# Turning the FFN hidden tile on TensorE instead of on VectorE and the DMA queues

## The chip, the cores and the metric

The kernel runs on one core of one Trainium2 chip. The metric is the device time of one execution in microseconds (us). Three executions of the kernel before gave 1161.88, 1162.03 and 1161.88 us, median 1161.88 us.

## What is computed

Four transformer layers run one after the other over 256 tokens of width 1024, in float32: two of a first block (an "even" and an "odd" mixer) and two of a second block (a hybrid mixer). Each layer is a mixer followed by a gated feed-forward network (FFN) with a hidden width of 2816. The change touches only the FFN:

```python
def swiglu(x, w_in, w_out):
    h = x @ w_in
    return (jax.nn.silu(h[..., :D_FF]) * h[..., D_FF:]) @ w_out

def swiglu_2(h, w_gate, w_up, w_down):
    return (jax.nn.silu(h @ w_gate) * (h @ w_up)) @ w_down

for layer in range(DEPTH):                       # DEPTH = 2, in each of the two blocks
    mix = ...                                    # even / odd / hybrid mixer
    x = layer_norm(ALPHA * x + mix, ...)
    x = layer_norm(ALPHA * x + swiglu(x, ffn_w_in[layer], ffn_w_out[layer]), ...)
```

The second product needs the hidden tile `silu(gate) * up` with the hidden index on the partitions, while the first product leaves it with the tokens there. So it has to be transposed between the two, and how that is done is the subject of this case.

## The kernel before

**Precision and weights.** Each float32 operand is split in two parts, a rounded `hi` and the rest `lo`, and each product is three matmuls, hi*hi, hi*lo(weights) and lo*hi (`three_passes`, L601 to L603). Weights come in units of 128 x 1024 numbers, through a ring of 12 slots (`N_W`). For each unit SyncE (SP) issues two loads of 256 KB (L530, L533) as soon as the unit 12 places earlier has been used, ScalarE (ACT) writes `w_hi` from `raw` (L1201), VectorE (DVE) writes `w_lo` (L1602), and TensorE (PE) does twelve matmuls of 128x512 with it. `raw` and `w_lo` share their memory.

**The FFN of a layer.** The hidden width is cut in NC = 11 chunks of 256 columns. A chunk takes four units, so 48 matmuls: tokens 0 to 127 (t = 0) and 128 to 255 (t = 1), each in a PSUM bank with 256 gate and 256 up columns. `first_chunks` runs chunks 0 and 1 with all of t = 0 ahead of t = 1; the nine others run in a hardware loop of three iterations with three chunks each (`pe.Fori`, `joint_chunk`). When a half is done, ACT computes the silu (L1503), DVE multiplies by the up part into `glu` (L2101). Then `down` runs the second product: 22 units over four PSUM banks. Each engine runs its own list of instructions in the order in which it is written, and semaphores tie them together.

**The turning of the hidden tile.** For each chunk DVE transposes `glu` in blocks of 32x32 into `turned` (`glu_turn`, L2107, two instructions). SP then issues four DMAs that carry blocks between partitions, `moved<-turned` (`move`, L550): these lie in SP's list between the loads of the weights, four chunks behind, and after the units 3, 7, 11 and 13 of the down projection (`MOVE_AFTER`). ACT splits `moved` into `h_hi` (`ffn_split`, L1510) and DVE into `h_lo` (L2116). As the 32-blocks come out in another order of the hidden index, `w_down` is loaded with its rows in that order: `"(k q i) n -> k i q n"`. SP's list is written out in full for all eleven chunks.

**Where TensorE already transposes.** In other places of the kernel PE transposes 128x128 blocks by a matmul against the identity matrix into PSUM: `turn_half` (L760), `turn_x` (L769), `turn_blocks` (L777), `turn_tile` (L784). In the rows they read `ps<-const,...`.

Of the kernel before, what the change touches and what calls it, by code (L numbers as in the profile page):

```python
# [5 lines left out]
ALU = mybir.AluOpType  # L6
ACT = mybir.ActivationFunctionType
AX_X = mybir.AxisListType.X
F32 = mybir.dt.float32
# [74 lines left out]
LOOP = 3  # L84


MOVE_AFTER = {3: NC - 4, 7: NC - 3, 11: NC - 2, 13: NC - 1}

# [78 lines left out]
def blocks_kernel(nc, a, out):  # L167
    ctx = ExitStack()
    with ctx:
# [37 lines left out]
        glu, _ = place("glu", [P, 2, NT, FC], F32)  # L207


        turned, _ = place("turned", [P, LOOP, 4, 2, NT, 32], F32)  # L210
        moved, _ = place("moved", [P, LOOP, 4, 2 * NT, 32], F32)
        assert top[0] <= nc.SBUF_PARTITION_SIZE_BYTES, top[0]
# [134 lines left out]
        def sem(name):  # L347
            return ctx.enter_context(nc.semaphore(name))
# [45 lines left out]
        quads_in = sem("quads_in")  # L394
        moved_in = [sem(f"moved_in{r}") for r in range(LOOP)]
        o_conv, o_back, o_spread, o_scaled = stage("o_conv", 1, [1]), stage("o_back", NT, [1]), stage("o_spread", NT, [1]), stage("o_scaled", NT, [1])
# [33 lines left out]
        def w_down(l):  # L430
            return a["ffn_w_out"][l] if l < 2 else a["w_down_2"][l - 2]
# [27 lines left out]
        def level_view(ap, m):  # L459

            return ap.rearrange("p b (j s m) -> p (b j) s m", s=2, m=m)

        def moved_at(l, c):

            r = c % LOOP
            return 64 * (len(range(r, NC, LOOP)) * l + c // LOOP + 1)

# [56 lines left out]
        def _(sp):  # L524
# [15 lines left out]

            def move(l, c):

                r = c % LOOP
                sp.wait_ge(h_turned.sem, h_turned.at(l, c))
                if c >= LOOP:
                    sp.wait_ge(h_low.sem, h_low.at(l, c - LOOP))
                elif l > 0:
                    sp.wait_ge(h_low.sem, h_low.at(l - 1, NC - 1))
                for a in range(4):
                    sp.dma_start(moved[:, r, a, :, :].rearrange("p f j -> p (f j)"),  # L550
                                 turned[32 * a:32 * (a + 1), r, :, :, :, :].rearrange("p q b t j -> p q (b t j)")
                                 ).then_inc(moved_in[r], 16)

            def load_x(t, h):
# [5 lines left out]
            for l in every:  # L560

                win = w_in(l).rearrange("(k p) n -> k p n", p=P)
                for c, col in enumerate(COLS[l]):
                    for q in range(4):
                        load(Unit(U_A[l] + 4 * c + q), win[2 * q, :, col:col + CH], win[2 * q + 1, :, col:col + CH], False,
                             l > 0 or c > 0 or q >= HALVED, (lambda: load_x(1, 0)) if (l, c, q) == (0, 0, 0) else None)
                        if (l, c, q) == (0, 0, 1):
                            load_x(0, 1)
                            load_x(1, 1)
                        if (l, c, q) == (0, 0, 3):  # L570
                            for row, src in prow_rows:
                                sp.dma_start(prow[row:row + src.shape[0], :], src).then_inc(prow_in, 16)

                wo = w_out(l).rearrange("(k p) n -> k p n", p=P)
                for i, k in enumerate(out_order(l)):
                    load(Unit(U_B[l] + i), wo[k, :, 0:CH], wo[k, :, CH:D], False)

                for c in range(NC):
                    ffn_chunk(l, c, 0, U_C[l] + 4 * c)
                    if c >= 4:  # L580
                        move(l, c - 4)
                wd = w_down(l).rearrange("(k q i) n -> k i q n", q=4, i=32)
                for k in range(KF):
                    load(Unit(U_D[l] + k), wd[k, :, :, 0:CH], wd[k, :, :, CH:D], False)
                    if k in MOVE_AFTER:
                        move(l, MOVE_AFTER[k])
            for t in range(NT):
# [8 lines left out]
        def _(pe):  # L596
# [126 lines left out]
            def down(l):  # L723
# [4 lines left out]
                pe.wait_ge(glu_done, glu_at(l, NC - 2, 1))  # L728
                for k in range(joint):
                    if k % 2 == 0:  # L730
                        pe.wait_ge(h_low.sem, h_low.at(l, k // 2))
                    rows_unit(Unit(U_D[l] + k), h_hi[:, k, :], h_lo[:, k, :], k == 0, False, (0, 1)).then_inc(w_used, 1)
# [406 lines left out]


            for l in every:
                hook = {"even": even_hook, "odd": odd_hook, "hyb": hyb_hook(l)}[LAYERS[l]]
# [26 lines left out]

                first_chunks(l, "C", U_C[l], FFN_BANK, free_ffn, lambda c, q: None)  # L1170
                with pe.Fori(0, (NC - 2) // LOOP) as j:
                    for r in range(LOOP):
                        units = [Unit(U_C[l] + 4 * (2 + r) + q, j) for q in range(4)]
                        joint_chunk(units, j * LOOP + (2 + r), FFN_BANK[(2 + r) % LOOP], free_ffn, lambda c, q: None)

# [3 lines left out]
        def _(act):  # L1179
# [324 lines left out]

            def ffn_split(l, c, r, n):

                act.wait_ge(moved_in[r], n)
                dst = h_hi[:, :, :].rearrange("p (c b) (t a j) -> p c (b t) a j", b=2, t=NT, a=4)[:, c, :, :, :]
                src = moved[:, r, :, :, :].rearrange("p a f j -> p f a j")
                nc.scalar.activation(dst, src, ACT.Copy).then_inc(h_high.sem, 1)  # L1510

# [13 lines left out]
            for l in every:  # L1525
# [63 lines left out]
                feed(U_D[l] + KF - KD + N_W)  # L1589
# [4 lines left out]
        def _(dve):  # L1594
# [508 lines left out]

            def glu_turn(l, c, r, t):

                dve.wait_ge(glu_done, glu_at(l, c, t))
                ins = V.transpose(turned[:, r, :, :, t, :].rearrange("p q b j -> p b q j"), glu[:, FFN_BUF[r], t, :])  # L2107
                if t:
                    ins.then_inc(h_turned.sem, 1)

            def ffn_split(l, c, r):
                dve.wait_ge(h_high.sem, c + h_high.at(l, 0))
                hi, lo = (u[:, :, :].rearrange("p (c b) (t a j) -> p c (b t) a j", b=2, t=NT, a=4)[:, c, :, :, :]
                          for u in (h_hi, h_lo))
                src = moved[:, r, :, :, :].rearrange("p a f j -> p f a j")
                V.tensor_tensor(lo, src, hi.bitcast(F32), ALU.subtract).then_inc(h_low.sem, 1)  # L2116

# [13 lines left out]
            for l in every:  # L2131
# [24 lines left out]
                x_split(2 * l + 1, 1)  # L2156
                glu_turn(l, 0, 0, 0)
                feed(U_C[l] + N_W)
                glu_part(l, 1, 1, 0)
                glu_part(l, 0, 0, 1)  # L2160
                glu_turn(l, 1, 1, 0)
                glu_turn(l, 0, 0, 1)
                feed(U_C[l] + 4 + N_W)
                glu_part(l, 1, 1, 1)
                glu_turn(l, 1, 1, 1)
                feed(U_C[l] + 8 + N_W)
                with dve.Fori(0, (NC - 2) // LOOP) as j:
                    for r in range(LOOP):
                        ffn_split(l, j * LOOP + r, r)
                        for t in range(NT):  # L2170
                            glu_part(l, j * LOOP + (2 + r), (2 + r) % LOOP, t)
                        for t in range(NT):
                            glu_turn(l, j * LOOP + (2 + r), (2 + r) % LOOP, t)
                        for q in range(4):
                            low(Unit(U_C[l] + 4 * (2 + r) + N_W + q, j))
                fed[0] += 4 * (NC - 2)
                ffn_split(l, NC - 2, (NC - 2) % LOOP)
                feed(U_D[l] + 14)
                ffn_split(l, NC - 1, (NC - 1) % LOOP)
                feed(U_D[l] + KF - KD + N_W)  # L2180
# [85 lines left out]
```

## Time and profile before

| | us |
|---|---|
| median of three runs | 1161.88 |
| the profiled execution | 1161.88 |
| its span, first to last instruction | 1160.1 |
| TensorE matmuls busy | 1147.4 (99%) |
| VectorE busy | 779.3 (67%) |
| ScalarE busy | 604.6 (52%) |
| GpSimd busy | 46.5 (4%) |
| mean DMA rate over the span | 195 GB/s |

The profiled execution took 1161.88 us, its span 1160.1 us; the 1.8 us between them lie outside the first and the last instruction. Matmuls are pipelined: a matmul that reads as 0.39 us long starts 0.23 us after the one ahead of it. So a busy time of PE is no sum of work, and what a piece of work costs on PE is read from the distances between starts.

### The profile page before, as it was taken

What the parts mean: (1) busy time and instruction counts of PE and PEld (TensorE: products, weight loads), DVE (VectorE), ACT (ScalarE), POOL (GpSimd) and SP (SyncE); (2) the same over time, 40 slices, a digit from 0 to 9 for tenths busy, and PEclk for the clock granted to TensorE, in tenths of its full rate; (3) what the DMA queues carried; (4) which work ended last, traced back from release to release, by engine and by line L of the source; (5) the groups of instructions that cost most, each with busy time, mean ns of one, the idle gap of its engine ahead of it and who ended that gap; (6) DMA issues with size and microseconds to landing.
All of it is one profiled execution on the core that took longest, in us unless ns stands there. A gap on an engine that the chain in (4) does not pass through costs nothing.

```text
span 1160.1 us, 18219 instructions
## 1 busy us (share of the span) xinstructions
PE 1147.4 (99%) x6746; PEld 938.9 (81%) x6746; DVE 779.3 (67%) x1149; ACT 604.6 (52%) x896; POOL 46.5 (4%) x82
## 2 busy tenths in 40 slices
PE   8999999999999999999999999999999999999998
PEld 6887888888868888888778888888887778888886
DVE  5798666548897865554778777566466877865641
ACT  5555544425964554443556665445356666654530
POOL 0200000000001000000100100000010011000000
PEclk9999999999999999999999999999999999999999
DMA  9756876745734687664575169777548514877650
GB/s 328 252 169 195 277 217 217 218 147 180 254 93 145 203 271 218 217 208 158 166 238 155 33 195 296 218 214 224 163 147 272 164 56 145 275 222 219 211 171 36
DMA packets 186440, 225.82 MB, mean 195 GB/s; under 512 B 15954, under 2 KB 130298, under 8 KB 186369
## 3 DMA queue, kind: packets, MB, share of 16 engines
q1 hardware_dynamic: 181184, 213.07, 58.2%
q10 hardware_dynamic: 4896, 11.58, 3.1%
q8 instruction: 44, 0.72, 0.3%
q0 software_dynamic: 288, 0.23, 0.1%
q14 instruction: 28, 0.22, 0.1%
HBM read 212.22 MB, written 1.06 MB: 184 GB/s over the span
## 4 chain that ended last, share of the span: by engine, by line
PE 49%; DVE 2%; issue 0%; ACT 0%; POOL 0%; POOLq 0%; DVEq 0%; ACTq 0%
PE ps L601 15%; PE ps L603 14%; PE ps L602 14%; DVE w_lo L1602 1%; PE ps L973 1%; PE ps L769 1%; PE ps L1056 1%; PE ps L1031 1%; PE ps L777 0%; PE ps L1003 0%; PE ps L784 0%; PE ps L1023 0%; PE ps L1020 0%; DVE nbuf L1922 0%; PE ps L1002 0%
## 5 line engine op out<-in xcount | busy, mean ns | idle before, releaser
L1602 DVE TENSOR_TENSOR w_lo<-raw,w_hi 128x1024 fp32r<-128x1024 f32 x377 | 445.4, 1216 | 122.2 <-ACT w_hi L1201 119.1
L1201 ACT ACTIVATE w_hi<-raw 128x1024 fp32r<-128x1024 f32 x377 | 383.3, 1056 | 153.0 <-DMA raw<-w_down 35.2
L601 PE MATMUL ps<-w_hi,a_hi 128*128 128x512 f32 x1039 | 409.1, 394 | 2.2 <-DVE w_lo L1602 1.1
L603 PE MATMUL ps<-w_hi,a_lo 128*128 128x512 f32 x1039 | 404.8, 390 | 0.0
L602 PE MATMUL ps<-w_lo,a_hi 128*128 128x512 f32 x1039 | 404.5, 389 | 0.0
L601 PEld LDWEIGHTS ps<-w_hi,a_hi 128*128 128x128 f32 x1039 | 195.0, 188 | 44.7 <-DVE w_lo L1602 2.1
L603 PEld LDWEIGHTS ps<-w_hi,a_lo 128*128 128x128 f32 x1039 | 195.0, 188 | 41.2
L602 PEld LDWEIGHTS ps<-w_lo,a_hi 128*128 128x128 f32 x1039 | 195.2, 188 | 39.1
L601 PE MATMUL ps<-w_hi,h_hi 128*128 128x512 f32 x480 | 188.3, 392 | 0.5 <-DVE h_lo L2092 0.4
L603 PE MATMUL ps<-w_hi,h_lo 128*128 128x512 f32 x480 | 186.9, 389 | 0.0
L602 PE MATMUL ps<-w_lo,h_hi 128*128 128x512 f32 x480 | 186.9, 389 | 0.0
L2101 DVE TENSOR_TENSOR glu<-silu,ps 128x256 f32<-128x256 f32 x88 | 36.8, 420 | 120.2 <-ACT silu L1503 120.2
L1503 ACT ACTIVATE silu<-ps 128x256 f32<-128x256 f32 x88 | 33.7, 384 | 157.3 <-PE ps L603 157.2
L601 PEld LDWEIGHTS ps<-w_hi,h_hi 128*128 128x128 f32 x480 | 90.1, 188 | 19.9 <-DVE h_lo L2092 0.9
L603 PEld LDWEIGHTS ps<-w_hi,h_lo 128*128 128x128 f32 x480 | 90.1, 188 | 18.8
L602 PEld LDWEIGHTS ps<-w_lo,h_hi 128*128 128x128 f32 x480 | 90.1, 188 | 18.3
L2207 POOL TENSOR_SCALAR stat<-stat 128x1 f32<-128x1 f32 (+1 forms) x26 | 14.7, 566 | 678.6 <-DVE stat L1653 404.4
L1211 ACT ACTIVATE a_hi<-ps 128x512 fp32r<-128x512 f32 x28 | 15.3, 596 | 47.2 <-PE ps L769 47.1
L2107 DVE STREAM_TRANSPOSE turned<-glu 128x256 f32<-128x256 f32 x88 | 34.1, 422 | 0.1
L1510 ACT ACTIVATE h_hi<-moved 128x512 f32 (+1 forms) x44 | 27.5, 625 | 11.8 <-DMA moved<-turned 9.8
L2116 DVE TENSOR_TENSOR h_lo<-moved,h_hi 128x512 f32 (+1 forms) x44 | 30.2, 686 | 1.8 <-ACT h_hi L1510 1.5
L1627 DVE TENSOR_TENSOR a_lo<-ps,a_hi 128x512 fp32r<-128x512 f32 x28 | 18.1, 686 | 12.9 <-ACT a_hi L1211 12.9
(224 smaller groups left out, 675.7 us busy)
## 6 DMA issues: line engine op xcount, KB each, us to landing
raw<-ffn_w_in SPq DMA_DIRECT2D x176, 256.0 KB, 4.1
raw<-w_in SPq DMA_DIRECT2D x96, 256.0 KB, 3.7
raw<-ffn_w_out SPq DMA_DIRECT2D x88, 256.0 KB, 3.1
raw<-w_gate SPq DMA_DIRECT2D x88, 256.0 KB, 3.3
raw<-w_up SPq DMA_DIRECT2D x88, 256.0 KB, 4.0
raw<-w_down SPq DMA_DIRECT2D x88, 256.0 KB, 3.2
moved<-turned SPq DMA_DIRECT2D x176, 64.0 KB, 2.6
raw<-od_w_in SPq DMA_DIRECT2D x40, 256.0 KB, 3.8
```

The source lines that it names most:

```text
L601: nc.tensor.matmul(ps[:, bank, :], hi, wh, start=first, stop=False)
L602: nc.tensor.matmul(ps[:, bank, :], hi, wl, start=False, stop=False)
L603: return nc.tensor.matmul(ps[:, bank, :], lo, wh, start=False, stop=last)
L1201: nc.scalar.activation(w_hi[:, v.slot, :], raw[:, v.slot, :], ACT.Copy).then_inc(w_high, 1)
L1211: nc.scalar.activation(a_hi[:, 4 * h:4 * h + 4, P * t:P * (t + 1)], tb[:, h, :].rearrange("p (b n) -> p b n", b=4), ACT.Copy).then_inc(x_h ...
L1503: nc.scalar.activation(silu[:, FFN_BUF[r], t, :], ps[:, FFN_BANK[r][t], 0:FC], ACT.Silu).then_inc(silu_done, 1)
L1510: nc.scalar.activation(dst, src, ACT.Copy).then_inc(h_high.sem, 1)
L1602: V.tensor_tensor(w_lo[:, v.slot, :], raw[:, v.slot, :], w_hi[:, v.slot, :].bitcast(F32), ALU.subtract).then_inc(w_low, 1)
L1627: V.tensor_tensor(a_lo[:, part[0], part[1]], tb[:, h, :].rearrange("p (b n) -> p b n", b=4), a_hi[:, part[0], part[1]].bitcast(F32), ALU.s ...
L2101: V.tensor_tensor(glu[:, FFN_BUF[r], t, :], silu[:, FFN_BUF[r], t, :], ps[:, FFN_BANK[r][t], FC:2 * FC], ALU.mult).then_inc(glu_done, 1)
L2107: ins = V.transpose(turned[:, r, :, :, t, :].rearrange("p q b j -> p b q j"), glu[:, FFN_BUF[r], t, :])
L2116: V.tensor_tensor(lo, src, hi.bitcast(F32), ALU.subtract).then_inc(h_low.sem, 1)
```

## The change

PE transposes each chunk of the hidden tile itself: four transposes of 128x128 straight from `glu` into PSUM bank 4 (`turn_ffn`). They stand in PE's list after the second unit of the next chunk (for the last chunk after the second unit of the down projection). ACT and DVE split from PSUM. The buffers `turned` and `moved`, DVE's transposes and the four DMAs of each chunk are gone, `w_down` is loaded in its natural order of rows, and SP's loads of the chunks 2 to 10 stand in a hardware loop, as those of the other engines do.

```diff
@@ sync @@
-            def move(l, c):
-                r = c % LOOP
-                sp.wait_ge(h_turned.sem, h_turned.at(l, c))
...
-                for a in range(4):
-                    sp.dma_start(moved[:, r, a, :, :]..., turned[32 * a:32 * (a + 1), r, :, :, :, :]...
-                                 ).then_inc(moved_in[r], 16)
-                for c in range(NC):
+                for c in range(2):
                     ffn_chunk(l, c, 0, U_C[l] + 4 * c)
-                    if c >= 4:
-                        move(l, c - 4)
-                wd = w_down(l).rearrange("(k q i) n -> k i q n", q=4, i=32)
+                with sp.Fori(0, (NC - 2) // LOOP) as j:
+                    for r in range(LOOP):
+                        ffn_chunk(l, j * LOOP + (2 + r), j, U_C[l] + 4 * (2 + r))
+                wd = w_down(l).rearrange("(k p) n -> k p n", p=P)
                 for k in range(KF):
-                    load(Unit(U_D[l] + k), wd[k, :, :, 0:CH], wd[k, :, :, CH:D], False)
-                    if k in MOVE_AFTER:
-                        move(l, MOVE_AFTER[k])
+                    load(Unit(U_D[l] + k), wd[k, :, 0:CH], wd[k, :, CH:D], False)
@@ tensor @@
                 for k in range(joint):
+                    if k == 2:
+                        turn_ffn(l, NC - 1, FFN_BUF[(NC - 1) % LOOP])
...
+            def turn_ffn(l, c, buf):
+                pe.wait_ge(glu_done, glu_at(l, c, 1))
+                if not isinstance(c, int) or c > 0:
+                    pe.wait_ge(h_low.sem, c + h_low.at(l, 0) - 1)
+                for b in range(2):
+                    for t in range(NT):
+                        tr = nc.tensor.transpose(tb[:, 0, SEQ * b + P * t:SEQ * b + P * (t + 1)],
+                                                 glu[:, buf, t, P * b:P * (b + 1)], ident)
+                tr.then_inc(h_turned.sem, 1)
...
-                first_chunks(l, "C", U_C[l], FFN_BANK, free_ffn, lambda c, q: None)
+                first_chunks(l, "C", U_C[l], FFN_BANK, free_ffn, lambda c, q: turn_ffn(l, 0, 0) if (c, q) == (1, 1) else None)
...
-                        joint_chunk(units, j * LOOP + (2 + r), FFN_BANK[(2 + r) % LOOP], free_ffn, lambda c, q: None)
+                        before = FFN_BUF[(1 + r) % LOOP]
+                        joint_chunk(units, j * LOOP + (2 + r), FFN_BANK[(2 + r) % LOOP], free_ffn,
+                                    lambda c, q: turn_ffn(l, j * LOOP + (1 + r), before) if q == 1 else None)
@@ scalar @@
-            def ffn_split(l, c, r, n):
-                act.wait_ge(moved_in[r], n)
...
+            def ffn_split(l, c):
+                act.wait_ge(h_turned.sem, c + h_turned.at(l, 0))
+                dst = h_hi[:, :, :].rearrange("p (c b) n -> p c b n", b=2)[:, c, :, :]
+                nc.scalar.activation(dst, blocks(0), ACT.Copy).then_inc(h_high.sem, 1)
...
                 feed(U_C[l] + 4 + N_W)
+                ffn_split(l, 0)
                 silu_part(l, 1, 1, 1)
...
-                        ffn_split(l, j * LOOP + r, r, j * 64 + moved_at(l, r))
+                        ffn_split(l, j * LOOP + (1 + r))
...
-                ffn_split(l, NC - 2, (NC - 2) % LOOP, moved_at(l, NC - 2))
-                feed(U_D[l] + 14)
-                ffn_split(l, NC - 1, (NC - 1) % LOOP, moved_at(l, NC - 1))
+                ffn_split(l, NC - 1)
@@ vector @@
-            def glu_turn(l, c, r, t):
-                dve.wait_ge(glu_done, glu_at(l, c, t))
-                ins = V.transpose(turned[:, r, :, :, t, :]..., glu[:, FFN_BUF[r], t, :])
...
+                V.tensor_tensor(lo, blocks(0), hi.bitcast(F32), ALU.subtract).then_inc(h_low.sem, 1)
...
                 feed(U_C[l] + 4 + N_W)
+                ffn_split(l, 0)
                 glu_part(l, 1, 1, 1)
-                glu_turn(l, 1, 1, 1)
...
-                        ffn_split(l, j * LOOP + r, r)
+                        ffn_split(l, j * LOOP + (1 + r))
                         for t in range(NT):
                             glu_part(l, j * LOOP + (2 + r), (2 + r) % LOOP, t)
-                        for t in range(NT):
-                            glu_turn(l, j * LOOP + (2 + r), (2 + r) % LOOP, t)
```

On PE, in the looped chunks of the FFN, between the second and the third unit of a chunk, the kernel before has only the register step that sets up the third unit's wait:

```order
L602 MATMUL ps<-w_lo_50,a_hi_53 128x512
L603 MATMUL ps<-w_hi_49,a_lo_54 128x512
L628 REGISTER_ALU
L601 MATMUL ps<-w_hi_49,a_hi_53 128x512
L602 MATMUL ps<-w_lo_50,a_hi_53 128x512
```

In the changed kernel (its line numbers are other ones; L574 to L576 are the three passes, `const_59` holds the identity matrix) the same place reads:

```order
L575 MATMUL ps<-w_lo_50,a_hi_53 128x512
L576 MATMUL ps<-w_hi_49,a_lo_54 128x512
L1118 ISA
L1124 MATMUL ps<-const_59,glu_69 128x128 x4
L601 REGISTER_ALU
L574 MATMUL ps<-w_hi_49,a_hi_53 128x512
```

Four transposes and their wait came in; no matmul of the products moved or went away.

On DVE, at the start of a layer's FFN (chunks 0 and 1), the kernel before has the two multiplications that end chunk 0, two block transposes, four weight units, and then the last multiplication of chunk 1 and its transpose:

```order
L2101 TENSOR_TENSOR glu<-silu,ps 128x256 x2
L2107 STREAM_TRANSPOSE turned<-glu 128x2x4x32 x2
L1602 TENSOR_TENSOR w_lo<-raw,w_hi 128x1024 x4
L2101 TENSOR_TENSOR glu<-silu,ps 128x256
L2107 STREAM_TRANSPOSE turned<-glu 128x2x4x32
```

and the changed kernel (L2087 is the multiplication, L1588 the weight part, L2093 the split):

```order
L2087 TENSOR_TENSOR glu<-silu,ps 128x256 x2
L1588 TENSOR_TENSOR w_lo<-raw,w_hi 128x1024 x4
L2093 TENSOR_TENSOR h_lo<-ps,h_hi 128x512
L2087 TENSOR_TENSOR glu<-silu,ps 128x256
```

The split of chunk 0 now stands ahead of the last multiplication of chunk 1, and the transposes are gone.

On SP, in the loads of an FFN, the kernel before has plain loads and, from chunk 4 on, four moves of 64 KB each between the chunks:

```order
L530 DMA raw_51<-ffn_w_in 128x2x256
L533 DMA raw_51<-ffn_w_in 128x2x256
L550 DMA moved_71<-turned_70 128x1x128 x4
L530 DMA raw_51<-ffn_w_in 128x2x256
L533 DMA raw_51<-ffn_w_in 128x2x256
```

and the changed kernel, in its loop (L517 and L520 are the two halves of a unit):

```order
L554 UNCONDITIONAL_BRANCH
L554 ISA
L517 ISA
L517 DMA raw_51<-ffn_w_in 128x2x256
L520 ISA
L520 DMA raw_51<-ffn_w_in 128x2x256
```

Each load now has a small instruction ahead of it that sets its address from a register, and the moves are gone.

## Rows read from the trace of the kernel before

**Rows 1.** The page, part 1: busy time, share of the span, instructions.

```profile
PE 1147.4 (99%) x6746; PEld 938.9 (81%) x6746; DVE 779.3 (67%) x1149; ACT 604.6 (52%) x896; POOL 46.5 (4%) x82
```

**Rows 2.** Windows over the four FFN stages: us, busy time of each engine, PEclk, DMA, GB/s.

```profile
84.00:272.00 188.00, 187.41 (x834) 154.80 (x834) 122.22 (x152) 86.34 (x107) 6.49 (x6) 1.00 0.69 214
385.00:560.00 175.00, 175.00 (x778) 144.97 (x777) 110.17 (x137) 81.10 (x101) 5.39 (x6) 1.00 0.72 224
682.00:860.00 178.00, 178.00 (x795) 147.53 (x794) 109.30 (x134) 86.22 (x113) 2.47 (x6) 1.00 0.69 217
984.00:1156.00 172.00, 170.37 (x754) 140.82 (x752) 95.78 (x120) 76.81 (x100) 1.59 (x4) 1.00 0.61 188
```

**Rows 3.** Waits, engine PE: total us, times, longest.

```profile
PE ps L601 <- DVE w_lo L1602: 1.1, 2, 0.6
```

**Rows 4.** Timeline, PE, odd layer: start us, us, operation; one group of four.

```profile
292.71 0.39 PE L603 MATMUL ps<-w_hi,a_lo 128*128 128x512 f32 x1
292.95 0.60 PE L777 MATMUL ps<-const,o_d 128*128 128x128 f32 x4
...
293.61 0.40 PE L602 MATMUL ps<-w_lo,a_hi 128*128 128x512 f32 x1
...
295.24 0.40 PE L603 MATMUL ps<-w_hi,a_lo 128*128 128x512 f32 x1
```

**Rows 5.** Timeline, PE: a group of eight.

```profile
311.34 0.40 PE L603 MATMUL ps<-w_hi,a_lo 128*128 128x512 f32 x1
311.57 1.04 PE L777 MATMUL ps<-const,p_qk 128*128 128x128 f32 x8
...
312.68 0.39 PE L602 MATMUL ps<-w_lo,a_hi 128*128 128x512 f32 x1
```

**Rows 6.** One line, L777: duration ns min/median/max, first and last start.

```profile
L777 PE MATMUL ps<-const,p_qk x48: 270/272/273, 311.6 to 925.2; 128*128 128x128 f32 x48
```

**Rows 7.** The page, part 5, path of the hidden tile: busy us, mean ns, idle before.

```profile
L2107 DVE STREAM_TRANSPOSE turned<-glu 128x256 f32<-128x256 f32 x88 | 34.1, 422 | 0.1
L1510 ACT ACTIVATE h_hi<-moved 128x512 f32 (+1 forms) x44 | 27.5, 625 | 11.8 <-DMA moved<-turned 9.8
L2116 DVE TENSOR_TENSOR h_lo<-moved,h_hi 128x512 f32 (+1 forms) x44 | 30.2, 686 | 1.8 <-ACT h_hi L1510 1.5
```

**Rows 8.** Timeline, ACT, steady FFN chunks of the third layer.

```profile
750.07 0.38 ACT L1503 ACTIVATE silu<-ps 128x256 f32<-128x256 f32 x1 [3.84 <-PE ps L603]
...
756.76 0.62 ACT L1510 ACTIVATE h_hi<-moved 128x512 f32 x1
...
793.58 0.39 ACT L1503 ACTIVATE silu<-ps 128x256 f32<-128x256 f32 x1 [3.53 <-PE ps L603]
```

**Rows 9.** Timeline, DVE, the same chunks.

```profile
751.83 0.42 DVE L2101 TENSOR_TENSOR glu<-silu,ps 128x256 f32<-128x256 f32 x1 [0.83 <-ACT silu L1503]
```

**Rows 10.** Timeline, SP, the same chunks: DMA issues.

```profile
751.33 0.37 SPq L530 DMA_DIRECT2D raw<-w_gate  x1
751.74 0.47 SPq L533 DMA_DIRECT2D raw<-w_up  x1
752.31 2.49 SPq L550 DMA_DIRECT2D moved<-turned  x4
```

**Rows 11.** Timeline, ACT, first two FFN chunks of the third layer.

```profile
691.49 0.39 ACT L1503 ACTIVATE silu<-ps 128x256 f32<-128x256 f32 x1 [2.10 <-PE ps L603]
...
698.32 0.37 ACT L1503 ACTIVATE silu<-ps 128x256 f32<-128x256 f32 x1
```

**Rows 12.** Timeline, DVE, the same two chunks.

```profile
691.91 0.42 DVE L2101 TENSOR_TENSOR glu<-silu,ps 128x256 f32<-128x256 f32 x1 [0.55 <-ACT silu L1503]
...
699.59 0.41 DVE L2101 TENSOR_TENSOR glu<-silu,ps 128x256 f32<-128x256 f32 x1
```

**Rows 13.** Timeline, PE, end of the last down projection.

```profile
1136.07 0.39 PE L602 MATMUL ps<-w_lo,h_hi 128*128 128x512 f32 x1
...
1137.43 0.39 PE L602 MATMUL ps<-w_lo,h_hi 128*128 128x512 f32 x1
```

More of the change, by code:

```diff
@@ L84 @@
 LOOP = 3
-MOVE_AFTER = {3: NC - 4, 7: NC - 3, 11: NC - 2, 13: NC - 1}
 def shape_constants():
@@ L207, in blocks_kernel @@
         glu, _ = place("glu", [P, 2, NT, FC], F32)
-        turned, _ = place("turned", [P, LOOP, 4, 2, NT, 32], F32)
-        moved, _ = place("moved", [P, LOOP, 4, 2 * NT, 32], F32)
         assert top[0] <= nc.SBUF_PARTITION_SIZE_BYTES, top[0]
@@ L394, in blocks_kernel @@
         quads_in = sem("quads_in")
-        moved_in = [sem(f"moved_in{r}") for r in range(LOOP)]
         o_conv, o_back, o_spread, o_scaled = stage("o_conv", 1, [1]), stage("o_back", NT, [1]), stage("o_spread", NT, [1]), stage("o_scaled", NT, [1])
@@ L461, in level_view @@
             return ap.rearrange("p b (j s m) -> p (b j) s m", s=2, m=m)
-        def moved_at(l, c):
-            r = c % LOOP
-            return 64 * (len(range(r, NC, LOOP)) * l + c // LOOP + 1)
         def tile_done(eng, t, l, phase, c=0):
@@ L539, in ffn_chunk @@
                     load(Unit(unit0 + q, j), gate[:, k, c, :], up[:, k, c, :], True)
-            def move(l, c):
-                r = c % LOOP
-                sp.wait_ge(h_turned.sem, h_turned.at(l, c))
[L545 to L548, printed above, removed]
-                for a in range(4):
-                    sp.dma_start(moved[:, r, a, :, :].rearrange("p f j -> p (f j)"),
-                                 turned[32 * a:32 * (a + 1), r, :, :, :, :].rearrange("p q b t j -> p q (b t j)")
-                                 ).then_inc(moved_in[r], 16)
             def load_x(t, h):
@@ L1503, in silu_part @@
                 nc.scalar.activation(silu[:, FFN_BUF[r], t, :], ps[:, FFN_BANK[r][t], 0:FC], ACT.Silu).then_inc(silu_done, 1)
-            def ffn_split(l, c, r, n):
-                act.wait_ge(moved_in[r], n)
-                dst = h_hi[:, :, :].rearrange("p (c b) (t a j) -> p c (b t) a j", b=2, t=NT, a=4)[:, c, :, :, :]
-                src = moved[:, r, :, :, :].rearrange("p a f j -> p f a j")
-                nc.scalar.activation(dst, src, ACT.Copy).then_inc(h_high.sem, 1)
+            def ffn_split(l, c):
+                act.wait_ge(h_turned.sem, c + h_turned.at(l, 0))
+                dst = h_hi[:, :, :].rearrange("p (c b) n -> p c b n", b=2)[:, c, :, :]
+                nc.scalar.activation(dst, blocks(0), ACT.Copy).then_inc(h_high.sem, 1)
             first_split(0, 0)
@@ L2102, in glu_part, with ffn_split @@
                                 ALU.mult).then_inc(glu_done, 1)
-            def glu_turn(l, c, r, t):
-                dve.wait_ge(glu_done, glu_at(l, c, t))
[L2107 to L2111, printed above, removed]
+            def ffn_split(l, c):
                 dve.wait_ge(h_high.sem, c + h_high.at(l, 0))
[L2113 to L2116, printed above, removed]
+                hi, lo = (u[:, :, :].rearrange("p (c b) n -> p c b n", b=2)[:, c, :, :] for u in (h_hi, h_lo))
+                V.tensor_tensor(lo, blocks(0), hi.bitcast(F32), ALU.subtract).then_inc(h_low.sem, 1)
             V.memset(nbuf[:, 0:P + SEQ], 0.0).then_inc(blank_set, 1)
@@ L2156, in _ @@
                 x_split(2 * l + 1, 1)
-                glu_turn(l, 0, 0, 0)
                 feed(U_C[l] + N_W)
@@ L2160, in _ @@
                 glu_part(l, 0, 0, 1)
-                glu_turn(l, 1, 1, 0)
-                glu_turn(l, 0, 0, 1)
                 feed(U_C[l] + 4 + N_W)
+                ffn_split(l, 0)
                 glu_part(l, 1, 1, 1)
-                glu_turn(l, 1, 1, 1)
                 feed(U_C[l] + 8 + N_W)
@@ L2176, in _ @@
                 fed[0] += 4 * (NC - 2)
-                ffn_split(l, NC - 2, (NC - 2) % LOOP)
-                feed(U_D[l] + 14)
-                ffn_split(l, NC - 1, (NC - 1) % LOOP)
+                ffn_split(l, NC - 1)
                 feed(U_D[l] + KF - KD + N_W)
```

## The prediction

> **What bounds the kernel now.** I read the page first: the matmuls of PE are busy for 99% of the span and VectorE for 67% [rows 1]. A share over the whole span hides stages, so I read windows next, one over the FFN stage of each layer, as the change touches nothing else. In them PE is busy for 187.41 of 188, 175.00 of 175, 178.00 of 178 and 170.37 of 172 us, the last window reaching past PE's last matmul [rows 2]. The granted clock is 1.00 in all four, which is the level of 2.4 GHz. So in an FFN PE waits for nobody, save 0.59 us in the first layer. The waits of PE say the same: its largest group on the weight part is 1.1 us in the whole execution [rows 3].
>
> A busy PE could still be a slow one, so the distances between starts count. Two silus of the same kind, four chunks apart, start at 750.07 and 793.58 us [rows 8]: 43.51 / 4 = 10.88 us a chunk, and 10.88 / 48 = 0.2267 us a matmul. Those four chunks hold register steps, satisfied waits and at least one turn of the loop; the period has no room for them beyond the matmuls, so a wait that is met, and its register step, cost nothing here. It follows that work taken off VectorE, ScalarE or the DMA queues in an FFN gives PE back next to nothing, and work put on PE lengthens the kernel by its full distance between starts.
>
> **What goes away.** DVE loses 88 block transposes, 34.1 us; the 44 splits on ACT (27.5 us) and on DVE (30.2 us) stay, with PSUM as their source [rows 7]. SP loses 44 times four moves, about 2.49 us of issuing a chunk [rows 10]. All of this lies beside the matmuls. The most it could give back is what PE idles in the FFN stages, 0.59 us in layer one (and that comes ahead of the first turning, so it stays). I take 0.
>
> **What PE gains in work.** 11 chunks x 4 layers x 4 = 176 transposes of 128x128, in 44 groups of four, each between two units of 128x512 matmuls. The same operation in the same form stands in the kernel already, so its price can be read. In the odd layer one group of four lies between such matmuls: the last matmul ahead of it starts at 292.71, the second behind it at 293.61 [rows 4]. That is 0.90 us where two plain distances are 0.453, so the group costs 0.447 us. The matmuls behind it stay a little slow for a while: the ninth behind the group starts at 295.24, and 2.53 - 9 x 0.2267 = 0.49 us. A group of eight gives 1.34 - 0.453 = 0.887 us by the short reading [rows 5]. The second four thus add 0.44 us, or 0.11 us for each transpose; a fixed part for entering and leaving does not show. I take 0.465 us a group, between the short and the long reading, nearer to the short one.
>
> 44 x 0.465 = 20.5 us. By 0.447 it is 19.7 us, by 0.49 it is 21.6 us.
>
> **The outer bounds of that price.** A transpose streams 128 columns where a matmul streams 512; if it cost a quarter of 0.2267 us, 0.057, the sum would be 176 x 0.057 = 10.0 us. If each took its whole recorded duration, 0.272 us [rows 6], it would be 47.9 us. The row of a real group lies between, and has the same neighbours as the new ones, so I stay with it.
>
> The Trainium skill, "TensorE: Matmul & The Clock Gate", Part 4: PE-mode transpose, gives a transpose of 128x128 about 275 ns in the context of a kernel, in another type. The recorded duration here agrees with that, 272 ns [rows 6], but the starts do not: eight of them and the edge cost 0.887 us, not 2.2 [rows 5]. An estimate by the page's figure would be 176 x 0.275 = 48.4 us, so a time near 1210 us.
>
> **The new waits.** Before a group PE waits for `glu_done` of that chunk and for `h_low` of the chunk before. Behind them in PE's list stands everything else, so any lateness is paid in full. Three places:
> - In the loop: the product of the second half starts at 751.83 and takes 0.42, done at 752.25 [rows 9]. PE has by then begun the next chunk; the silu of the first half started at 750.07, half a unit (6 matmuls, 1.36 us) ahead of that of the second, so the next chunk begins near 751.1, and the group is due after 24 matmuls, 5.44 us, at 756.5. Over 4 us to spare. Before, the split on ACT stood at 756.76 [rows 8]; now it follows the group, at about 757.2, ahead of a silu that is due 10.88 us after 750.07, at 760.9, and later still by the group. Nothing is late. The wait on `h_low` is for a split nearly a chunk old.
> - Chunk 0, where the second half of chunk 0 is followed by only two half units (12 matmuls, 2.72 us) before the group. In the third layer the silu starts at 691.49 and the product at 691.91, done at 692.33 [rows 11, 12]. PE ended that half near 691.1, so the group is due at 693.8: 1.5 us to spare.
> - Chunk 1, whose last product now stands behind the split of chunk 0 on both engines. It started at 699.59 [rows 12] after a silu at 698.32 [rows 11]. One ACT split (0.625) and one DVE split (0.686) [rows 7] ahead of it make it end at 701.3 at worst. The group is due after the second half of chunk 1 and two units of chunk 2, counted from 691.1: 48 matmuls or 10.88 us, plus the first group of 0.47: 702.5. 1.2 us to spare.
>
> At the down projection the last group is due after two units and the product is done in time as in the loop. Its split feeds unit 20 of 22, eighteen units of 2.72 us later.
>
> **SP's loop.** A unit's two loads cost SP 0.37 + 0.47 us of issuing per 2.72 us [rows 10], and the ring is 12 units deep. With addresses from registers no row shows the price. Even at three times 0.84 us, 2.52, it would keep up. From below the price is less than nothing, as the moves go. I take 0. `w_down` is read in rows of the same size as before, so nothing is put on it.
>
> **The sum.** The profiled execution took 1161.88 us, the same as the median of the runs. 1161.88 + 20.5 + 0 = 1182.4 us, slower by 1.8%.
>
> **Rivals.**
> - *A product comes late at chunk 0 or 1.* Both margins rest on ACT, whose weight parts just ahead wait for loads, and each layer has both places. If the loads shift by 2.5 us, PE pays about 1 us at each of 8 places: 8 us, 1190 us. For it: the two margins are 1.5 and 1.2 us. Against it: the loads are tied to PE's own progress, and the moves that stood in their way are gone. It decides once a product ends over 1.2 us later than in the rows.
> - *The transposes cost their whole duration.* 1161.9 + 47.9 = 1209.8 us. For it: the recorded 272 ns [rows 6]. Against it: two groups that show 0.11 us each [rows 4, 5].
> - *SP's loop becomes the bound.* If the pair of loads took 4 us rather than 0.84, a looped chunk would last 16 us instead of 10.9: 36 x 5.1 = 184 us, 1346 us. Only from 2.72 us a pair on does it cost anything.
> - *Faster: the traffic that goes was slowing the matmuls.* A matmul of 512 columns at 2.4 GHz is 0.2133 us of streaming, and the distance is 0.2267. If VectorE's transposes and the moves in SBUF made up that 0.0133 us, all 3168 FFN distances ((11 x 48 + 22 x 12) per layer x 4 layers) would gain 42 us against 20.5 paid: 1140 us. It decides from a gain of 0.0065 us a matmul on. Against it: at the end of the last down projection, where no chunk is left to turn or to move, starts at 1136.07 and 1137.43 are six matmuls apart, 0.2267 us each, the very same distance [rows 13].
>
> The Trainium skill, "VectorE: DVE Perf Modes", Rules for kernel authors, tells to transpose 128x128 on TensorE if the result may lie in PSUM. That speaks for the change where VectorE is the bound, and by it the 34.1 us of rows 7 would be the gain. Here VectorE is busy for 67% [rows 1] and PE does not wait for it in an FFN [rows 2].
>
> **How the numbers follow.** The forecast, groups at their read price and no new stall, has 0.85: its own range is 1180 to 1185 us. A late product has 0.07, whole durations 0.02, SP's loop 0.01. Faster by contention gone has 0.02. The remaining 0.03 is a group cheaper than any read here, towards the lower bound of 10.0 us, 1172 us. What a measurement of this kernel can tell from no change is about 0.2%, 2.3 us. Slower by more than that: 0.96. Within: 0.01, for groups that cost almost nothing. Faster: 0.03, with a little added for what I have not seen. The range, 1179 to 1188 us, holds the forecast and the smaller forms of a late product, and leaves the cases far off outside.
>
> **What would show it.** In the profile of the changed kernel: 176 matmuls `ps<-const,glu` of 0.27 us, whose groups of four put some 0.9 us between the matmul ahead and the second behind; a chunk of 11.35 us between silus; PE busy for the whole of the FFN windows as now; VectorE down by about 34 us; no wait of PE on `glu` in chunks 0 and 1. It is wrong if the chunk is longer than 11.4 us (the price of a group), if PE waits for `glu` or `h_lo` (the margins), if the distance between plain matmuls is no longer 0.2267 (contention), or if ACT waits for weight loads so long that PE waits for `w_lo` (SP's loop).

## The result, and the profile after

The changed kernel takes 1182.72 us, median of four runs (1182.58 to 1182.89). The kernel before took 1161.95 us beside it (1161.88 to 1162.41). The ratio is 1.0176, with a 95% interval of 1.0162 to 1.0191: slower by 20.8 us, or 1.8%. The forecast was 1182.4 us.

The page of the changed kernel (busy time, share of the span, instructions; then two groups with busy us, mean ns and idle time ahead of them):

```profile
PE 1168.7 (99%) x6922; PEld 956.9 (81%) x6922; DVE 755.0 (64%) x1061; ACT 602.3 (51%) x896; POOL 46.5 (4%) x82
...
L1497 ACT ACTIVATE h_hi<-ps 128x512 f32 (+1 forms) x44 | 26.2, 595 | 43.2 <-PE ps L1124 41.5
...
L1124 PE MATMUL ps<-const,glu 128*128 128x128 f32 x176 | 26.3, 272 | 0.0
```

The matmuls are as busy as before, 99% of a span that is 20.5 us longer (1180.6 against 1160.1 us); VectorE has gone from 67% to 64% [rows 1]. The group of 176 matmuls with `glu` is new, and no time of idling stands in front of it. The split on ScalarE costs nearly what it did in [rows 7] (595 ns where it was 625), and now it waits for the transposes.

The windows over the four FFN stages, moved and widened with the kernel (us, busy time of each engine, granted clock, share and rate of the DMA engines):

```profile
84.00:276.00 192.00, 191.41 (x873) 158.29 (x872) 115.20 (x129) 86.26 (x107) 6.48 (x6) 1.00 0.61 194
389.00:569.00 180.00, 180.00 (x821) 149.20 (x820) 104.62 (x116) 81.66 (x102) 4.68 (x6) 1.00 0.63 202
691.00:873.00 182.00, 182.00 (x833) 150.74 (x832) 102.29 (x112) 86.53 (x113) 1.87 (x5) 1.00 0.60 193
1001.00:1177.00 176.00, 173.92 (x789) 143.79 (x787) 88.75 (x98) 74.06 (x98) 1.72 (x4) 1.00 0.53 167
```

As in [rows 2], PE is busy for whole windows, save 0.59 us in the first layer and the tail of the last, and the clock is 1.00. Less is moved per second (167 to 202 GB/s where it was 188 to 224), and that bought nothing.

The timeline of PE around one group, and PE's waits for the weight part, the longest of which lies in the first FFN:

```profile
769.31 0.39 PE L576 MATMUL ps<-w_hi,a_lo 128*128 128x512 f32 x1
769.54 0.60 PE L1124 MATMUL ps<-const,glu 128*128 128x128 f32 x4
769.90 0.47 PE L574 MATMUL ps<-w_hi,a_hi 128*128 128x512 f32 x1
770.21 0.39 PE L575 MATMUL ps<-w_lo,a_hi 128*128 128x512 f32 x1
```

```profile
PE ps L574 <- DVE w_lo L1588: 1.0, 2, 0.6
```

The last matmul ahead of the group starts at 769.31, the second behind it at 770.21: 0.90 us, so 0.447 us more than two plain distances (the short reading), the number of [rows 4] to the last digit. I took this reading at all 44 groups: it is 0.437 or 0.447 us at each, and 0.46 or 0.47 us when 24 matmuls behind the group are counted (the long reading). 44 x 0.467 = 20.5 us, which is the whole difference of the spans. The wait is the one of [rows 3], at nearly the same size.

ScalarE in the looped chunks of the third layer, and VectorE there:

```profile
763.03 0.38 ACT L1492 ACTIVATE silu<-ps 128x256 f32<-128x256 f32 x1 [3.51 <-PE ps L576]
...
770.27 0.60 ACT L1497 ACTIVATE h_hi<-ps 128x512 f32 x1 [1.27 <-PE ps L1124]
774.38 0.38 ACT L1492 ACTIVATE silu<-ps 128x256 f32<-128x256 f32 x1 [3.51 <-PE ps L576]
...
808.41 0.38 ACT L1492 ACTIVATE silu<-ps 128x256 f32<-128x256 f32 x1 [3.51 <-PE ps L576]
```

```profile
764.79 0.42 DVE L2087 TENSOR_TENSOR glu<-silu,ps 128x256 f32<-128x256 f32 x1 [0.92 <-ACT silu L1492]
```

Four chunks take 808.41 - 763.03 = 45.38 us, 11.345 each, where it was 10.88 [rows 8]. The product is done at 764.79 + 0.42 = 765.21, the group starts at 769.54, so 4.3 us were to spare.

### The profile page after: what moved, and what is told of

Same layout as the page of the kernel before. It is cut to its first block, busy times and chain, and to the rows that moved or that the text cites. A ratio compares the mean times of both kernels' runs of the same rounds, so it can differ in the third digit from the quotient of the medians.

```text
span 1180.6 us, 19059 instructions
## 1 busy us (share of the span) xinstructions
PE 1168.7 (99%) x6922; PEld 956.9 (81%) x6922; DVE 755.0 (64%) x1061; ACT 602.3 (51%) x896; POOL 46.5 (4%) x82
## 4 chain that ended last, share of the span: by engine, by line
PE 49%; DVE 2%; issue 0%; ACT 0%; POOL 0%; POOLq 0%; DVEq 0%; ACTq 0%
PE ps L574 15%; PE ps L576 14%; PE ps L575 14%; PE ps L1124 1%; DVE w_lo L1588 1%; PE ps L948 1%; PE ps L744 1%; PE ps L1031 1%; PE ps L1006 1%; PE ps L752 0%; PE ps L978 0%; PE ps L759 0%; PE ps L998 0%; PE ps L995 0%; DVE nbuf L1908 0%
## 5 line engine op out<-in xcount | busy, mean ns | idle before, releaser
L1588 DVE TENSOR_TENSOR w_lo<-raw,w_hi 128x1024 fp32r<-128x1024 f32 x377 | 446.0, 1222 | 136.0 <-ACT w_hi L1190 133.0
L574 PE MATMUL ps<-w_hi,a_hi 128*128 128x512 f32 x1039 | 413.5, 398 | 2.1 <-DVE w_lo L1588 1.0
L576 PE MATMUL ps<-w_hi,a_lo 128*128 128x512 f32 x1039 | 405.7, 390 | 0.0
L574 PEld LDWEIGHTS ps<-w_hi,a_hi 128*128 128x128 f32 x1039 | 195.2, 188 | 43.5 <-DVE w_lo L1588 2.1
L576 PEld LDWEIGHTS ps<-w_hi,a_lo 128*128 128x128 f32 x1039 | 195.1, 188 | 41.6
L574 PE MATMUL ps<-w_hi,h_hi 128*128 128x512 f32 x480 | 188.8, 393 | 0.5 <-DVE h_lo L2078 0.4
L576 PE MATMUL ps<-w_hi,h_lo 128*128 128x512 f32 x480 | 187.1, 390 | 0.0
L2087 DVE TENSOR_TENSOR glu<-silu,ps 128x256 f32<-128x256 f32 x88 | 37.0, 420 | 132.5 <-ACT silu L1492 132.4
L574 PEld LDWEIGHTS ps<-w_hi,h_hi 128*128 128x128 f32 x480 | 90.2, 188 | 19.6 <-DVE h_lo L2078 0.9
L576 PEld LDWEIGHTS ps<-w_hi,h_lo 128*128 128x128 f32 x480 | 90.1, 188 | 18.8
L1497 ACT ACTIVATE h_hi<-ps 128x512 f32 (+1 forms) x44 | 26.2, 595 | 43.2 <-PE ps L1124 41.5
L2093 DVE TENSOR_TENSOR h_lo<-ps,h_hi 128x512 f32 (+1 forms) x44 | 30.4, 690 | 21.2 <-ACT h_hi L1497 21.1
L1398 ACT ACTIVATE g_e<-g_z 128x512 f32<-128x512 f32 x16 | 10.1, 632 | 31.9 <-DVE g_z L1954 31.8
L1124 PE MATMUL ps<-const,glu 128*128 128x128 f32 x176 | 26.3, 272 | 0.0
```

The source lines that it names most:

```text
L574: nc.tensor.matmul(ps[:, bank, :], hi, wh, start=first, stop=False)
L576: return nc.tensor.matmul(ps[:, bank, :], lo, wh, start=False, stop=last)
L1124: tr = nc.tensor.transpose(tb[:, 0, SEQ * b + P * t:SEQ * b + P * (t + 1)], glu[:, buf, t, P * b:P * (b + 1)], ident)
L1497: nc.scalar.activation(dst, blocks(0), ACT.Copy).then_inc(h_high.sem, 1)
L1588: V.tensor_tensor(w_lo[:, v.slot, :], raw[:, v.slot, :], w_hi[:, v.slot, :].bitcast(F32), ALU.subtract).then_inc(w_low, 1)
L2087: V.tensor_tensor(glu[:, FFN_BUF[r], t, :], silu[:, FFN_BUF[r], t, :], ps[:, FFN_BANK[r][t], FC:2 * FC], ALU.mult).then_inc(glu_done, 1)
```

## The experiments

Eight kernels ran beside the kernel before, on two occasions (before: 1162.38 and 1162.21 us there, against 1161.95 in the first comparison, so a difference to the changed kernel is good to some 0.4 us). Theory 1 is the one of the prediction: a transpose costs PE 0.11 us, all of it at the end of the kernel, and nothing else in the change has a price. The rivals are that the old path slowed the matmuls and its removal paid back a part (theory 2), that a part of the loss is a wait or SP's loop (theory 3), and that the price belongs to a group and not to a transpose.

### Without any transpose

```diff
 def turn_ffn(l, c, buf):
-    pe.wait_ge(glu_done, glu_at(l, c, 1)) ...
-    ... nc.tensor.transpose(...) x4
+    return
 def ffn_split (scalar and vector):
-    source blocks(0), after h_turned
+    source glu[:, buf, :, :], after glu_done
```

> The changed kernel without any transpose of the hidden tile: PE's 176 transposes are left out, ScalarE and VectorE split glu as it stands, so the second product is not that of the reference. Theory 1 (a group of four costs PE 0.465 us and nothing that left VectorE, ScalarE or the queues was worth anything): 1182.7 - 44 x 0.465 = 1162.2 us, the same as the kernel before within 0.2%. Theory 2 (the block transposes and moves of the kernel before slowed its matmuls, and that gain is hidden in the result): the time falls below 1159 us. Theory 3 (a part of the loss is a wait or SP's loop and not the transposes): it stays above 1165 us.

Measured: 1162.25 us, ratio 1.0001 (0.9991 to 1.001). From its page:

```profile
PE 1147.5 (99%) x6746; PEld 939.4 (81%) x6746; DVE 751.6 (65%) x1061; ACT 599.9 (52%) x896; POOL 46.6 (4%) x82
```

VectorE was busy for 751.6 us and the queues had none of the moves, so all the relief of the change was there and none of its cost. The result is the kernel before, to 0.2 us. Theory 2 is refuted: the old path cost PE nothing. So is theory 3 for SP's loop and for the new order of the splits, which are in this kernel as well. PE's new waits are not in it; that they cost nothing is read from the changed kernel, where PE idles 0.0 us in front of the 176 transposes.

### Both paths at once

```diff
 # the kernel before, VectorE's transposes and the moves kept
+            def turn_ffn(l, c, buf):
+                pe.wait_ge(glu_done, glu_at(l, c, 1))
+                ... four transposes of glu into bank 4, not read by anyone
+                tr.then_inc(pe_turned.sem, 1)
...
+                    if k == 2: turn_ffn(l, NC - 1, ...)      # and after q == 1 of each chunk, as in the change
...
+                    dve.wait_ge(pe_turned.sem, ...)          # vector: before glu is written again
```

> The kernel before, with its VectorE transposes and moves as they are, plus PE's four transposes of each chunk at the place where the changed kernel has them, their result unused. Theory 1: 1161.9 + 20.5 = 1182.4 us, the same as the changed kernel, though VectorE and the queues do all their old work too. Theory 2 (relief of VectorE and the queues paid back a part): over 1185 us. Theory 3 (the loss is in the changed waits of the splits or in SP's loop): clearly under 1182 us.

Measured: 1182.66 us, ratio 1.0174 (1.0157 to 1.0191), within 0.1 us of the changed kernel. From its page:

```profile
PE 1168.5 (99%) x6922; PEld 956.6 (81%) x6922; DVE 779.2 (66%) x1149; ACT 604.8 (51%) x896; POOL 46.5 (4%) x82
```

VectorE was busy for 779.2 us, as in [rows 1]. The groups read 0.444 us on average (0.437 to 0.447) by the short reading and 0.467 by the long one. With the first experiment this closes the account from both sides: the transposes alone make the whole difference, with or without the old work beside them.

### Two, eight, and one at a time

```diff
 # e_twice
-                for b in range(2):
+                for b in (0, 1, 0, 1):
 # e_half
-                for b in range(2):
+                for b in range(1):
 # e_spread: in the loop, one transpose each after q = 1, in the middle of q = 2, after q = 2, in the middle of q = 3
+                    hook(c, q - 0.5)
+            def turn_piece(l, c, buf, n): ...   # n = 0 waits, n = 3 signals
```

> The changed kernel with each group of four transposes done twice in a row, so eight. Theory 1, with 0.11 us for each transpose and no fixed part per group: 1182.7 + 176 x 0.11 = 1202.1 us. If a group has a fixed part (entering and leaving) of 0.1 us or more, and a transpose costs less, the sum is 1182.7 + 44 x 0.36 = 1198.5 us or less. If the read price rests on the group being short (whole durations of 0.27 us), 1182.7 + 47.9 = 1230 us.

Measured: 1201.91 us, 1.0339 (1.0322 to 1.0357), so 19.2 us for 176 more, 0.109 us each. That is theory 1 to 0.2 us, 3.4 us above the time that went with a fixed part and 28 us below the one for whole durations. One of its groups on PE:

```profile
770.25 0.39 PE L576 MATMUL ps<-w_hi,a_lo 128*128 128x512 f32 x1
770.48 1.03 PE L1124 MATMUL ps<-const,glu 128*128 128x128 f32 x8
...
771.59 0.39 PE L575 MATMUL ps<-w_lo,a_hi 128*128 128x512 f32 x1
```

> The changed kernel with two transposes for each chunk instead of four; the second half of each chunk's hidden columns is left as the bank holds it, so the output is not that of the reference. Theory 1: 88 transposes of 0.11 us fewer, 1182.7 - 9.7 = 1173.0 us. If a fixed part of 0.1 us or more is paid per group and the rest is split over the four, 1182.7 - 44 x 2 x 0.09 = 1174.8 us or more.

Measured: 1174.12 us, 1.0104 (1.0088 to 1.0119). That is 8.6 us less than the changed kernel and not 9.7, a value between the two expectations: the two that went saved 0.195 us a group, and the two that stayed cost 0.27.

> The changed kernel with the four transposes of chunks 1 to 9 (36 of 44 groups) taken apart: one each after the second unit, in the middle of the third, after the third and in the middle of the fourth, six matmuls between two of them. Theory 1 (the price is 0.11 us for each transpose, wherever it stands, and no fixed part): 1182.7 us. Rival (a part of the 0.465 us belongs to the change from wide to narrow and back, and is paid per group): with 0.05 us for each entry, 108 more entries cost 5.4 us, 1188 us. Other rival (a single transpose hides in the gap that the wide matmuls leave between streaming and distance, 0.2267 against 0.2133): 144 transposes cost 0.01 to 0.05 us less each, 1176 to 1181 us.

Measured: 1185.51 us, 1.0200 (1.0186 to 1.0214), 2.8 us more than the changed kernel. The timeline of PE in that kernel, around one of the single transposes:

```profile
771.67 0.39 PE L576 MATMUL ps<-w_hi,a_lo 128*128 128x512 f32 x1
771.90 0.27 PE L1123 MATMUL ps<-const,glu 128*128 128x128 f32 x1
771.92 0.48 PE L574 MATMUL ps<-w_hi,a_hi 128*128 128x512 f32 x1
772.24 0.39 PE L575 MATMUL ps<-w_lo,a_hi 128*128 128x512 f32 x1
```

The distance from the last matmul ahead to the second behind is 772.24 - 771.67 = 0.57, so 0.117 us for one by the short reading. The averages over all groups of each kernel, short reading and long (24 matmuls behind the group for 4 and 8, twelve for 2, six for 1, which is all that lies between the singles):

| transposes in a row | short, us | long, us | long, per transpose |
|---|---|---|---|
| 1 | 0.121 | 0.137 | 0.137 |
| 2 | 0.227 | 0.27 | 0.135 |
| 4 | 0.445 | 0.467 | 0.117 |
| 8 | 0.88 | 0.91 | 0.113 |

So theory 1 holds for the bulk, and its words "no fixed part" are wrong. From four to eight a transpose costs 0.11 us; with that price some 0.03 us of a group of one or four is left over, and 0.05 of a group of two. It is the long reading that shows this: behind each group, whatever its length, the plain matmuls lose some 0.02 to 0.05 us in total before they are back at 0.2267, and that is paid once per group. The expectation of 0.05 us per entry was too much: 108 more entries cost 2.8 us, 0.026 each. A transpose does not hide between wide matmuls either. No split or bunching in this range makes the change cheap; by the table, one group of eight instead of two of four would save 0.03 us.

### The group where its input is late

```diff
 # e_start: in the loop, ahead of the first unit of the next chunk
+                hook(c, -1)
...
-                                    lambda c, q: turn_ffn(l, j * LOOP + (1 + r), before) if q == 1 else None)
+                                    lambda c, q: turn_ffn(l, j * LOOP + (1 + r), before) if q == -1 else None)
 # e_early: one unit earlier than in the change, in all 44 places (one half unit after chunk 0)
-                                    ... if q == 1 else None)
+                                    ... if q == 0 else None)
```

> The changed kernel with the group of chunks 1 to 9 placed at the start of the next chunk instead of after its second unit (36 of 44 groups; chunk 0 and the last one stay). The product then is not ready: it ends about 1.15 us after the matmuls of its chunk. Theory 1 (the margin of 4 us was what made the wait free): PE stands 1.0 to 1.4 us at each, 36 x 1.2 = 43 us, 1226 us. If PE's list can be overtaken by the matmuls behind the waiting group, nothing changes: 1182.7 us.

Measured: 1241.71 us, 1.0689 (1.0662 to 1.0717), 59 us more than the changed kernel and not 43. PE's wait in that kernel, and two of its groups, the first one in the third layer's loop and a steady one:

```profile
PE ps L1125 <- DVE glu L2088: 46.8, 36, 3.7
```

```profile
737.20 0.39 PE L576 MATMUL ps<-w_hi,a_lo 128*128 128x512 f32 x1
741.32 0.65 PE L1125 MATMUL ps<-const,glu 128*128 128x128 f32 x4 [3.73 <-DVE glu L2088]
...
779.41 0.39 PE L576 MATMUL ps<-w_hi,a_lo 128*128 128x512 f32 x1
780.88 0.65 PE L1125 MATMUL ps<-const,glu 128*128 128x128 f32 x4 [1.08 <-DVE glu L2088]
781.29 0.48 PE L574 MATMUL ps<-w_hi,a_hi 128*128 128x512 f32 x1
781.60 0.40 PE L575 MATMUL ps<-w_lo,a_hi 128*128 128x512 f32 x1
```

ScalarE ahead of the first of them:

```profile
732.00 1.05 ACT L1191 ACTIVATE w_hi<-raw 128x1024 fp32r<-128x1024 f32 x1
734.15 1.06 ACT L1191 ACTIVATE w_hi<-raw 128x1024 fp32r<-128x1024 f32 x1 [1.10 <-DMA raw<-w_up]
736.54 1.06 ACT L1191 ACTIVATE w_hi<-raw 128x1024 fp32r<-128x1024 f32 x1 [1.32 <-DMA raw<-w_up]
737.95 1.06 ACT L1191 ACTIVATE w_hi<-raw 128x1024 fp32r<-128x1024 f32 x1 [0.35 <-DMA raw<-w_up]
738.91 0.58 ACT L1498 ACTIVATE h_hi<-ps 128x512 fp32r<-128x512 f32 x1
739.39 0.38 ACT L1493 ACTIVATE silu<-ps 128x256 f32<-128x256 f32 x1
```

In the steady chunk the last matmul starts at 779.41, the group at 780.88, and the second matmul behind it 1.74 us later than plain; without the 0.45 of the group, 1.29 us of standing. The 32 places of this kind read 1.60 or 1.75 us, 41 us in sum beyond their groups, close to 1.2 each as expected. The other four are what was missed: after chunk 1 the silu stands in ScalarE's list behind four weight parts, which wait for their loads one by one, and behind the split of chunk 0. It starts at 739.39 and PE stands 3.7 us. The four places read 3.8 to 4.4 us, 15 us in sum beyond their groups. Behind three of them PE loses 1.2 to 1.6 us more, 4.4 us in sum, and that is its clock. Three windows of this kernel, in the columns of [rows 2] (the third but last number is the granted clock): the wait in the third layer, the time behind it, and the time behind the same wait in the fourth layer.

```profile
736.00:741.00 5.00, 1.59 (x7) 0.96 (x6) 3.66 (x5) 4.11 (x6) 0.00 (x0) 1.00 1.07 372
743.00:746.00 3.00, 3.00 (x8) 2.35 (x8) 3.00 (x4) 1.71 (x3) 0.00 (x0) 0.50 0.54 119
1062.00:1066.00 4.00, 4.00 (x21) 3.34 (x20) 3.92 (x4) 2.99 (x4) 0.00 (x0) 1.00 0.50 181
```

After the stand of 3.7 us the granted clock was 0.50, the level of 1.2 GHz, and the matmuls there start 0.43 us apart instead of 0.2267. The same followed the stands of 3.1 and 3.3 us in the first two layers; after the one of 3.25 us in the fourth layer, and after the 32 short ones, the clock stayed at 1.00. 41 + 15 + 4.4 is 60 us, the difference of the spans (1240.7 against 1180.6 us). The spread of the four runs goes the same way at its ends: the slowest (1246.35 us) had the lowest mean clock, 0.991, the fastest (1240.07 us) the highest, 0.997. The plain reading of a list (what is queued in front of the releaser) would have told of the four long waits, and I had read it for the margin but not for this expectation; of the clock the expectation had nothing.

> The changed kernel with every group one unit earlier: in the loop and in the down projection after the first unit of the next chunk, in chunks 0 and 1 one half unit earlier. Theory 1 with the margins read from the trace: in the steady chunks the product ends 1.2 us after its chunk and the group comes 2.7 us after it, so nothing is lost; after chunk 0 the margin of 1.5 us falls to about 0.1, and after chunk 1, where with the group at the start of the chunk TensorE stood for 3.4 to 3.8 us, 2.7 us of these are covered and 0.7 to 1.1 us are not: 4 x 0.9 = 3.6 us, 1186.3 us. If a group also needs slack of its own beyond the product's end (a wait of more than 1 us in the steady chunks), 36 x 1 us more, over 1210 us.

Measured: 1184.38 us, 1.0191 (1.0177 to 1.0205), 1.7 us more than the changed kernel. In the trace the other groups cost what they did, 0.437 or 0.447 us where all their records are there. The four behind chunk 1 cost 1.097, 0.877, 0.777 and 1.087 us, so 2.1 us too much in sum where 3.6 were expected. None stands behind chunk 0, though its margin was down to a few tenths. So the places behind chunk 1 have the least to spare, and in the steady chunks one unit is enough.

### SP's list written out

```diff
-                for c in range(2):
-                    ffn_chunk(l, c, 0, U_C[l] + 4 * c)
-                with sp.Fori(0, (NC - 2) // LOOP) as j: ...
+                for c in range(NC):
+                    ffn_chunk(l, c, 0, U_C[l] + 4 * c)
```

> The changed kernel with SyncE's loads of an FFN written out for all eleven chunks, as in the kernel before, instead of the loop with addresses from registers. Theory 1 (the loop of loads is hidden behind a ring of 12 units): 1182.7 us, no difference beyond 0.2%. Rival (the register steps cost something that reaches TensorE): 1180 us or less.

Measured: 1182.42 us, 1.0174 (1.016 to 1.0188), 0.3 us from the changed kernel and inside both intervals. The loads in the loop of the changed kernel, from its timeline of SP:

```profile
767.16 0.37 SPq L517 DMA_DIRECT2D raw<-w_gate  x1
767.63 0.42 SPq L520 DMA_DIRECT2D raw<-w_up  x1
```

Two loads in 0.89 us, from 767.16 to the end of the second at 768.05, where it was 0.37 and 0.47 us [rows 10]. Against 2.72 us a unit the loop of SP has no price that reaches PE.

## Why the prediction was right, point by point

The time and what it is made of came out as forecast. Two side steps did not: that a group has no fixed part, and how far VectorE's busy time would fall.

**What bounds the kernel.** Right. The kernel without transposes has 28 us less of busy time on VectorE and none of the moves, and it gained 0.1 us.

**The price of a group.** Right in size: 0.465 us taken, 0.467 read over 44 groups. It came from one group of four in the odd layer, with the same operation, the same shape and the same neighbours on both sides. That it hit to 0.002 us is luck: 0.465 was chosen between two readings of that one group, 0.447 and 0.49, which span 19.7 to 21.6 us. By the short one the sum would have been 0.9 us too small, by the long one 1.0 us too large, since the groups in the FFNs lose less behind them than the one in the odd layer. The sentence that a fixed part does not show was wrong, as the table above tells; in the sum it did no harm, because the row it came from was of the same length of group.

The figure of the Trainium skill, "TensorE: Matmul & The Clock Gate", Part 4: PE-mode transpose, that the prediction weighed, 275 ns for a transpose in a kernel's context, is a duration: the trace shows 272 ns on average for the 176, and 0.11 to 0.12 us for what each costs. Going by the duration would have missed by 27 us.

**The new waits.** Right: PE waits at none of the 44 groups. The margins as predicted and as measured in the third layer are 1.5 and 1.7 us behind chunk 0, 1.2 and 2.2 behind chunk 1, over 4 and 4.3 in the loop. For chunk 1 the first was a worst case, and what softened it is seen in VectorE's rows of the changed kernel (below them, PE's group):

```profile
708.48 1.22 DVE L1588 TENSOR_TENSOR w_lo<-raw,w_hi 128x1024 fp32r<-128x1024 f32 x1 [0.26 <-ACT w_hi L1190]
709.62 0.68 DVE L2093 TENSOR_TENSOR h_lo<-ps,h_hi 128x512 fp32r<-128x512 f32 x1
710.22 0.41 DVE L2087 TENSOR_TENSOR glu<-silu,ps 128x256 f32<-128x256 f32 x1
...
712.81 0.60 PE L1124 MATMUL ps<-const,glu 128*128 128x128 f32 x4
```

The product ends at 710.22 + 0.41 = 710.63, and the group starts at 712.81. ScalarE's split ran while VectorE was still at its weight parts, so only one of the two splits lay in the way.

**VectorE down by about 34 us.** Wrong. It fell by 24.3 us, from 779.3 to 755.0. The 34.1 us of [rows 7] add the durations of 88 instructions, and instructions in a row overlap, as three rows of VectorE's timeline of the kernel before show:

```profile
762.71 0.42 DVE L2101 TENSOR_TENSOR glu<-silu,ps 128x256 f32<-128x256 f32 x1 [0.83 <-ACT silu L1503]
763.04 0.76 DVE L2107 STREAM_TRANSPOSE turned<-glu 128x256 f32<-128x256 f32 x2
763.73 2.32 DVE L1602 TENSOR_TENSOR w_lo<-raw,w_hi 128x1024 fp32r<-128x1024 f32 x2
```

The product runs to 763.13, and the first transpose has begun at 763.04. The two transposes have 0.84 us of duration and take 0.76, and the weight part begins 0.07 us before they end. The busy time of an engine counts such overlaps once. Over the whole traces VectorE's durations add to 842.7 us before and 808.5 after, 34.2 less; the overlaps were 63.4 us and are 53.5, 9.9 less, and 34.2 - 9.9 = 24.3. The transposes had 10.0 us of overlap: 3.0 with each other, 3.3 with the product ahead of them, 3.7 with the weight part behind. Nothing hung on this step, but as a gain on an engine that binds it would have been too large by 40%.

**SP's loop.** Right at 0: the kernel with the list written out is 0.3 us from it.

**The rivals.** Contention that goes is refuted (`e_none`, `e_both`), whole durations are (`e_twice`, 0.109 us each), SP's loop is (`e_flat`), and a late product did not occur, though its price is real where it does (`e_start`): 1.3 us in a steady chunk, 3 us and more behind chunk 1.

None of the eight was faster than the kernel before. The numbers suggest the opposite move, other transposes of TensorE put on VectorE and the queues. That has not been tried, and the ones that remain feed a product at once.

## What to carry to other kernels

On an engine that is busy for the whole of a stage, price each instruction that you add by the distance between starts, read at a place where the same operation stands between the same neighbours, not by its recorded duration (here 0.11 against 0.27 us) and not by the load taken off other engines. A wait in the list of the engine that binds is free as long as its input is ready before it is reached; so put the consumer behind as much independent work as the buffers allow, and look for the one place where the producer's own list is long (here behind the second chunk, where four weight parts stand in front of it). Where TensorE is that engine, a transpose by VectorE and DMA that looks clumsy can be the cheaper one as long as both have room; here it is, by 20.8 us.

## What was not expected of the hardware

The matmuls behind a group of transposes stay slightly slow for up to a dozen starts, 0.02 to 0.05 us in sum for each group, and hardly more behind eight transposes than behind one. And a group that PE had to wait for is hardly dearer in itself: in the steady chunk of the kernel with the group at the start, 0.41 us pass from its first transpose to the next wide matmul (780.88 to 781.29), where it is 0.36 us without a wait (769.54 to 769.90).

The clock can make a long wait dearer than its length. In the kernel with the group at the start, three of four stands of 3.1 to 3.7 us were followed by a stretch at a granted clock of 0.50, which cost 1.2 to 1.6 us on top. The stand of 3.25 us in the fourth layer was not, though the one of 3.1 us in the first was, so its length alone does not tell which ones pay. No run here separates what does.
